# A ring of rounded weight quarters with four places instead of five

## The diff under test

The ring gets four places, the halves of `wh` and `wl`. Place 0 is that of quarter 0, and the ring skips one place at the third down stage. ScalarE rounds quarter q + 4 behind its other work for quarter q (before: q + 5), and quarters 0 to 3 wait for the chunk whose half they take.

```diff
-AHEAD = 5
+AHEAD = 4
 
 
 def ring(q):
-    return (4 + q + sum(q >= at for at in PIECE_AT.values())) % 5
+    return (q + (q >= PIECE_AT[2])) % 4
...
                     if place_used(q):
                         act.wait_ge(s["quad_used"], g0 + place_used(q))
-                    elif q:
-                        act.wait_ge(s["chunk_used"], n0 + 2 + (q + 1) // 2)
+                    else:
+                        act.wait_ge(s["chunk_used"], n0 + 3 + q // 2)
                     c = slice(0, quad_cols(q))
                     ac.activation(quad_part(q, False)[:, c], quad_source(q, False)[:, c], ACT.Copy).then_inc(s["quad_hi"], 1)
...
                 first_silu(1)
                 hi(3)
                 x_sum(3)
-                hi(4)
                 for q in range(QN):
```

## What the kernel has to compute

```python
def swiglu_half(x, w1, w3, w2):
    return 0.5 * ((jax.nn.silu(x @ w1) * (x @ w3)) @ w2)

for l in range(2):
    x = layer_norm(ALPHA * x + swiglu_half(x, ffn1_w1[l], ffn1_w3[l], ffn1_w2[l]), ...)
    ...
    x = layer_norm(ALPHA * x + swiglu_half(x, ffn2_w1[l], ffn2_w3[l], ffn2_w2[l]), ...)
```

## Where the time went without the edit

| what | us |
|---|---|
| median of 3 executions | 2752.28 (2749.74 to 2758.32) |
| the profiled execution's own time | 2761.57 |
| its span, first to last instruction | 2759.8 |
| TensorE matmuls busy | 2682.9 (97%) |
| VectorE, ScalarE, GpSimd busy | 1450.5, 1298.8, 1202.4 |
| TensorE waiting, 640 to 1010 us (one feed-forward part) | 0.3 for the hidden tile's lo part (GpSimd, L2410), 0.6 in the norm behind it |

### One profiled run, no edit

How to read it: one execution, slowest core, us unless ns; L and a number is a source line. 1 busy time by engine, 2 the same in 40 slices (tenths; PEclk the granted TensorE clock), 3 DMA queues, 4 the chain that set the end, 5 groups by cost and what they waited for, 6 DMA issues and landing times.

```text
span 2759.8 us, 54624 instructions
## 1 busy us (share of the span) xinstructions
PE 2682.9 (97%) x22500; PEld 2332.2 (85%) x22500; DVE 1450.5 (53%) x1966; ACT 1298.8 (47%) x1727; POOL 1202.4 (44%) x545
## 2 busy tenths in 40 slices
PE   7999999999999999989999999999999988999997
PEld 5778877888998988777899898898988777889896
DVE  5756654435453463563745357453553553746355
ACT  6666564323453445552445344353535553435353
POOL 3344443312564614270256462554633353165463
PEclk9999999999999999999999999999999999999999
DMA  5122122223232312101223232223312201322331
GB/s 193 47 85 76 52 89 77 92 92 124 109 121 77 123 64 94 68 15 39 104 105 122 81 123 88 98 92 115 116 54 102 71 17 33 107 107 93 107 122 48
DMA packets 34601, 244.04 MB, mean 88 GB/s; under 512 B 3856, under 2 KB 3904, under 8 KB 6208
## 3 DMA queue, kind: packets, MB, share of 16 engines
q1 hardware_dynamic: 32544, 232.88, 23.2%
q0 software_dynamic: 1824, 7.93, 0.8%
HBM read 238.63 MB, written 2.16 MB: 87 GB/s over the span
## 4 chain that ended last, share of the span: by engine, by line
PE 80%; issue 10%; POOL 5%; DVE 4%; ACT 1%; DMA 0%; POOLq 0%; DVEq 0%; SPq 0%; ACTq 0%
PE ps L3057 23%; PE ps L3067 17%; PE ps L2975 8%; PE ps L2181 6%; PE ps L2124 6%; PE ps L2173 3%; POOL wl L2415 2%; PE ps L3020 2%; PE ps L3246 2%; PE ps L3197 2%; PE ps L2274 1%; PE ps L2259 1%; PE ps L2245 1%; POOL wl L1723 1%; POOL hl L2410 1%
## 5 line engine op out<-in xcount | busy, mean ns | idle before, releaser
L1723 POOL TENSOR_TENSOR wl<-raw,wh 128x2048 fp32r<-128x2048 f32 x56 | 257.1, 4592 | 485.1 <-ACT wh L2473 381.1
L2415 POOL TENSOR_TENSOR wl<-rawf,wh 128x1024 fp32r<-128x1024 f32 (+1 forms) x108 | 258.9, 2402 | 192.8 <-ACT wh L2495 192.8
L2415 POOL TENSOR_TENSOR wl<-raw,wh 128x1024 fp32r<-128x1024 f32 (+1 forms) x96 | 222.1, 2314 | 254.2 <-ACT wh L2495 254.2
L3057 PE MATMUL ps<-xh,wl 128*128 128x256 f32 x1152 | 326.0, 283 | 0.0
L3057 PE MATMUL ps<-xl,wh 128*128 128x256 f32 x1152 | 326.0, 283 | 0.0
L3057 PE MATMUL ps<-xh,wh 128*128 128x256 f32 x1152 | 325.9, 283 | 0.0
L3067 PE MATMUL ps<-hh,wh 128*128 128x512 f32 x704 | 276.5, 393 | 1.0 <-POOL hl L2410 1.0
L3067 PE MATMUL ps<-hl,wh 128*128 128x512 f32 x704 | 274.1, 389 | 0.0
L3067 PE MATMUL ps<-hh,wl 128*128 128x512 f32 x704 | 274.1, 389 | 0.0
L3057 PE MATMUL ps<-th,wh 128*128 128x256 f32 x864 | 244.5, 283 | 0.0
L3057 PE MATMUL ps<-tl,wh 128*128 128x256 f32 x864 | 244.5, 283 | 0.0
(11 more groups left out here) (456 smaller groups left out, 6873.5 us busy)
## 6 DMA issues: line engine op xcount, KB each, us to landing
raw<-stream SPq DMA_DIRECT2D x152, 1024.0 KB, 4.8
rawf<-stream SPq DMA_DIRECT2D x64, 1024.0 KB, 4.9
btw<-bias_rows POOLq DMA_DIRECT2D x2, 1536.0 KB, 9.1
x<-x_in SPq DMA_DIRECT2D x4, 512.0 KB, 5.8
x<-x_in POOLq DMA_DIRECT2D x2, 1024.0 KB, 8.5
out<-x SPq DMA_DIRECT2D x4, 512.0 KB, 2.6
sgp<-sg POOLq DMA_DIRECT2D x2, 640.0 KB, 4.0
cst<-consts SPq DMA_DIRECT2D x1, 1108.0 KB, 11.0
```

What stands on the lines that cost most here:

```text
L1723: nc.gpsimd.tensor_tensor(wl[:, p, :], raw[:, p, :], wh[:, p, :].bitcast(F32), ALU.subtract).then_inc(s["chunk_lo"], 1)
L2415: gp.tensor_tensor(quad_part(q, True)[:, c], quad_source(q, True)[:, c], quad_part(q, False)[:, c].bitcast(F32), ALU.subtract).then_inc(s[ ...
L3057: mm = te.matmul(ps[:, bank, 256 * m:256 * m + 256], quad_part(q, low)[:, c], r[:, k, :], start=(fresh and m + k + n == 0), stop=(m == 1 a ...
```

## Forecast, written ahead of the run

TensorE was taken to bound the feed-forward blocks, so delayed weight roundings add time. Terms of 6.3 + 3 + 4.5 = 13.8 us a block, 55 us in four, on about 2752 us gave 2808 us, range 2784 to 2832.

## Measured

New time over old: 1.0295, so slower.

| | median us | range | runs | ratio to the kernel before, 95% interval |
|---|---|---|---|---|
| before | 2751.01 | 2749.48 to 2758.32 | 4 | |
| after | 2836.06 | 2833.01 to 2837.21 | 4 | 1.0295, 1.028 to 1.031 |

The change makes the kernel 85 us slower by the medians. The two profiled spans differ by less, 2834.5 less 2759.8 = 74.7 us, because the profiled execution of before (2761.57) happened to lie 10.6 us above the median of its kernel. Where the time is looked for in the two traces, it is these 74.7 us that have to be found.

What follows compares the result with a forecast made beforehand.

Steps and rivals of the forecast that it cites:

- TensorE bounds the feed-forward parts, so a hold-up of the weights' parts adds to the time: Feed-forward blocks: TensorE waited only 0.3 us in a whole block, so whatever holds up the next rounded weights adds time.
- TensorE empty for 6.3 us ahead of chunk 3: Start of each of four blocks: quarter 0 waits for chunk 2 until 680.5, delaying chunk 3's rounding; 6.3 us without work.
- About 3 us more in the first pair: First pair, at the fourth and fifth product: following VectorE, ScalarE and GpSimd in order gave about 3 us more.
- 2.5, 1 and 1 us at the ends of the three pieces: Piece ends: GpSimd does 1.86 us of quarter's rest before the hidden rest TensorE needs; 4.5 us a block.
- Elsewhere a lead of four still leaves about 1.5 us or more per product, so nothing is lost: Outside block starts, first pairs and piece ends: the shorter lead was claimed to cost nothing.
- The sum of 13.8 us a part: Each feed-forward block: 6.3 at the start, 3 in the first pair and 4.5 at piece ends.
- The terms that the prediction had, 55 us: All four feed-forward blocks together: 13.8 us a block was claimed to add 55 us.
- the median of 2752 us: Whole kernel: the time of about 2752 us at which it would stay if slack in the queues took up the rest.

Runs made afterwards that it cites:

- the first four experiments: Changed kernel: quarter 0 behind chunk 3, 2796.87 us; fourth down quarter first, 2812.71. Kernel before: quarter 0 waiting for chunk 2, 2793.15; lead of four, five places, 2780.76.
- the last two: Changed kernel with VectorE's sum ahead of the next pair's lo part, 2826.28 us; changed kernel with all three orders moved, 2772.26 us.

## Looking back

### Why the prediction was right in its direction and its mechanism, and too small

2808 us were predicted, with 2832 us as the upper end; the kernel took 2836.06 us, 85 us more than before. The main cause was named rightly. Every operand is split in a part that ScalarE rounds and the rest, its lo part, which VectorE or GpSimd makes. A feed-forward part begins with whole chunks of weights and goes on with quarters of chunks; the hidden tile is what its products of w1 and w3 give for the product with w2. In each of four parts the first quarter, quarter 0, now goes into the place that chunk 2 still holds. ScalarE waits there for TensorE, and the rounding of chunk 3, which TensorE needs next, stands behind that wait in ScalarE's order. This costs about 39 of the 85 us: moving quarter 0 behind chunk 3 in the changed kernel took 39.2 us off (2796.87 us), and putting that one wait into the kernel before added 39.3 us (2793.15 us). The Trainium skill, PSUM — Partial Sum Buffer, under Engine vs sequencer instructions, calls the queues of ScalarE, VectorE and GpSimd strictly first in, first out. The trace agrees: ScalarE stood idle for 18.93 us ahead of quarter 0, and only behind it rounded chunk 3, at 683.06 us, where the kernel before did so at 669.90.

Two steps of the prediction failed, and both made it too small: its sum had no term for the clock behind an idle stretch of TensorE, and it held that the shorter lead costs nothing inside the pieces. Point by point:

- **TensorE bounds the feed-forward parts, so a hold-up of the weights' parts adds to the time: right.** The new waits of TensorE that the waits view names sum to 50.9 us, and its matmuls were as many as before.
- **TensorE empty for 6.3 us ahead of chunk 3: right to a tenth.** The trace has 6.3 us in each part. The terms were quarter 0, a sum of x, chunk 3's rounding and VectorE's rest of it, 1.06 + 1.04 + 1.92 + 2.29. They take 6.1 us in the trace, for two of them start 0.1 us before the one ahead is recorded as ended, and the handing over from and to TensorE takes the other 0.2 us.
- **About 3 us more in the first pair: 2.2 us.** TensorE waited 1.3 us for a sum of VectorE and 0.9 us for a lo part of GpSimd.
- **2.5, 1 and 1 us at the ends of the three pieces, where GpSimd does a quarter of w2 ahead of the hidden tile: 4.2 us more than before, longest 2.7 us.** With that quarter rounded first again, these waits fell from 18.0 to 4.1 us in the whole kernel, and the time by 23.4 us.
- **"Elsewhere a lead of four still leaves about 1.5 us or more per product, so nothing is lost": wrong.** VectorE's queue has no such margin. In a pair of chunks, done with seven products, the sixth (A22) needs a sum of VectorE. Ahead of that sum VectorE has the lo part of the next pair's first quarter, and in the changed kernel that quarter can be rounded only when the pair's fourth product, S3, is through. VectorE idles 2.13 us there and TensorE loses 0.39 us, 24 times, 9.4 us. With the sum put ahead of that lo part the gaps were gone and the time fell by 9.8 us. With five places and the shorter lead the gaps did not appear either, so it is the missing place that makes them.
- **The sum of 13.8 us a part had no term for the clock: wrong, and of the same size.** After the 6.3 us of idleness TensorE went on at a granted clock of 0.50, and beyond the wait chunks 2 and 3 took 3.0, 2.3, 3.1 and 2.1 us longer in the four parts, 10.5 us. Over all stretches of the span in which the windows view shows a clock of 0.50, TensorE was busy for 40 us in the kernel before and for 60 us after the change. At full clock the work would have taken half of that, so the clock adds 10 us net.

So 50.9 us of waits, 9.4 us of short gaps and 10 us of clock make 70 of the 74.7 us between the two spans. For the other 4 us there is an estimate only: by the starts of the matmuls a new wait costs 0.2 to 0.3 us more than the waits view names, and there are 20 of them, 4 to 6 us. The terms that the prediction had, 55 us, measured 51; the rest of its error is the clock, the gaps, these 4 us, and the 10.6 us by which the profiled execution of the kernel before lay over its median. The prediction was rightly put on the median of 2752 us. A part of these 10.6 us goes with the granted clock, which was 0.990 in that execution and 0.991 to 0.993 in the shortest ones of the same kernel; the rest stays open.

Whether the ring itself was at fault was tested too. With four places but quarter 0 rounded behind chunk 3, the quarter of w2 ahead of the hidden tile and VectorE's sum ahead of the next pair's lo part, the kernel was 14.4 us slower than before (ratio 1.0052), and 11.9 us of that are waits in the first pairs and for hidden tiles that these moves left. So nearly all of the loss lies in the three orders; whether the rest is the price of four places was not tested.

### What to carry to other kernels

When a buffer is taken away, look first for the one operation whose new place is still in use when it is issued, and add up what its engine has in line behind it: here one such wait in ScalarE's queue, met once in each of four parts, cost 39 us, four times as much as the gaps in the steady run of the pairs. Moving the operation behind the work that the bounding engine needs next gave that back. Give a longer idle stretch of TensorE a second term for the low clock behind it (here 2.1 to 3.1 us behind 6.3), and check a shorter lead in every queue that carries what the bounding engine waits for, not only in those that make the buffer's contents.

### What the runs showed of the hardware

- Behind an idle stretch of 6.3 us TensorE went on at a half clock in all four parts of the changed kernel. Behind one of 2.7 us it did so in two of four, though it is the same place in the program. What decides is not shown. These are the 8 us behind the four stretches (windows view of after; the granted clock is the third number from the end):

```profile
732.20:740.20 8.00, 7.87 (x35) 6.51 (x36) 2.12 (x4) 3.34 (x4) 3.72 (x3) 1.00 0.33 120
1439.70:1447.70 8.00, 7.89 (x27) 6.35 (x28) 1.38 (x2) 2.61 (x3) 3.74 (x3) 0.79 0.24 100
1817.60:1825.60 8.00, 7.95 (x35) 6.60 (x36) 2.20 (x4) 3.42 (x5) 3.64 (x2) 1.00 0.30 111
2525.20:2533.20 8.00, 7.93 (x28) 6.44 (x29) 1.38 (x2) 2.61 (x3) 3.67 (x3) 0.79 0.23 97
```

  With the shorter lead alone in the kernel before, all four such stretches were followed by a lower clock, 0.79 to 0.82 over 8 us.

- The kernel before had medians of 2751.01, 2753.82 and 2757.88 us beside the changed kernel, the first four experiments and the last two. Differences of 5 to 10 us between kernels are therefore to be read beside the executions of before that go with them. A part of the spread goes with the clock: of the ten executions beside the last two kernels, the four shortest (2750.0 to 2753.7 us) had a mean granted clock of 0.991 to 0.993, and the six longest (2757.5 to 2760.5 us) 0.989 or 0.990.
